# Two-layer hybrid attention encoder: order of score matmuls and transposes in the differential attention

### What is the reference?

```python
def block(args):
    qb, bi = args
    qpos = bi * BLOCK + jnp.arange(BLOCK, dtype=jnp.int32)
    bias = table[:, t5_bucket(kpos[None, :] - qpos[:, None])]
    sc = jnp.einsum('bqhmd,bkhmd->bmhqk', qb, k).astype(jnp.float32) * scale + bias[None, None]
    p = jax.nn.softmax(sc, axis=-1)
    a = p[:, 0] - lam * p[:, 1]
    return jnp.einsum('bhqk,bkhd->bqhd', a.astype(v.dtype), v)
```

### What was edited?

The call that makes the second half of the first map's scores moves ahead of the last batch of transposes of the unit three before. Nothing else is altered.

```diff
                     on = n < UNITS
                     if on:
                         scores(n, 0, 0)
+                        scores(n, 0, 1)
                     turns(n - LAG - 1, 3)
-                    if on:
-                        scores(n, 0, 1)
                     products(n, 0)
                     turns(n - LAG, 0)
                     if on:
```

### Where does the old version spend its time?

How to read it: one execution, slowest core, us unless ns; L and a number is a source line. 1 busy time by engine, 2 the same in 40 slices (tenths; PEclk the granted TensorE clock), 3 DMA queues, 4 the chain that set the end, 5 groups by cost and what they waited for, 6 DMA issues and landing times. The chain is left out here.

```text
span 4090.5 us, 51527 instructions
## 1 busy us (share of the span) xinstructions
PE 3788.4 (93%) x19002; PEld 2626.4 (64%) x19002; DVE 2234.5 (55%) x3991; ACT 1657.8 (41%) x2882; POOL 2488.2 (61%) x1393
## 2 busy tenths in 40 slices
PE   8999999999989899789889999999999898997898
PEld 8788774555546565558787897755555465655587
DVE  3012135555569999675430021255555699996754
ACT  3112104333358888661031121033333588886610
POOL 1221326877769999755512213277777699997555
PEclk9999999999989999999989999999999899999999
DMA  5333534342220222325353335323322202223353
GB/s 178 124 138 117 169 115 109 78 101 64 57 56 1 56 56 52 91 83 184 130 177 124 129 120 152 130 57 75 75 65 57 56 1 56 56 52 90 88 181 129
DMA packets 179680, 391.38 MB, mean 96 GB/s; under 512 B 17854, under 2 KB 98984, under 8 KB 167784
## 3 DMA queue, kind: packets, MB, share of 16 engines
q1 hardware_dynamic: 178568, 386.70, 33.9%
q10 hardware_dynamic: 864, 1.41, 0.2%
HBM read 254.88 MB, written 135.67 MB: 95 GB/s over the span
## 5 line engine op out<-in xcount | busy, mean ns | idle before, releaser
L1279 POOL TENSOR_TENSOR mla_sum_pool<-mla_sum_pool,mla_probs 128x1024 f32<-128x1024 f32 (+1 forms) x336 | 777.9, 2315 | 207.0 <-ACT mla_probs L1240 182.2
L1297 DVE TENSOR_REDUCE carry_row_max<-psum 128x1 f32<-128x512 f32 x688 | 474.4, 690 | 413.6 <-PE psum L1112 409.1
L1240 ACT ACTIVATE mla_probs<-psum 128x1024 f32<-128x1024 f32 x384 | 373.3, 1021 | 693.6 <-PE psum L1149 686.4
L1545 ACT ACTIVATE diff_probs<-psum,diff_shift 128x1024 f32<-128x1024 f32 x512 | 566.1, 1111 | 195.3 <-DVE diff_shift L1620 189.7
L1613 DVE TENSOR_REDUCE diff_row_max<-psum 128x1 f32<-128x1024 f32 x512 | 612.5, 1218 | 52.5 <-PE psum L1480 38.3
L1492 PE MATMUL psum<-ident,diff_probs 128*128 128x128 f32 x2048 | 329.8, 284 | 107.1 <-DVE diff_turned L1647 72.6
L624 PE MATMUL psum<-in_x_hi,in_w_hi 128*128 128x512 f32 x1024 | 404.5, 395 | 2.7 <-ACT in_mla_val L733 2.7
L624 PE MATMUL psum<-carry_firsts,in_w_hi 128*128 128x512 f32 x1024 | 404.8, 395 | 0.0
L624 PE MATMUL psum<-in_x_hi,in_w_lo 128*128 128x512 f32 x1024 | 401.6, 392 | 0.0
L1492 PEld LDWEIGHTS psum<-ident,diff_probs 128*128 128x128 f32 x2048 | 215.8, 141 | 285.5 <-issue 188.5
L1162 PE MATMUL psum<-mla_probs,mla_v_op 128*64 128x512 f32 x1536 | 373.1, 607 | 0.0
(11 more groups left out here) (206 smaller groups left out, 7369.1 us busy)
## 6 DMA issues: line engine op xcount, KB each, us to landing
in_w_raw<-in_w_in SPq DMA_DIRECT2D x64, 512.0 KB, 3.9
split_d<-in_out SPq DMA_DIRECT2D x64, 512.0 KB, 2.6
raw_d<-in_out SPq DMA_DIRECT2D x32, 512.0 KB, 2.6
mq_d<-in_out SPq DMA_DIRECT2D x48, 256.0 KB, 3.4
mk_d<-in_out SPq DMA_DIRECT2D x48, 256.0 KB, 3.8
carry_firsts<-split_d SPq DMA_DIRECT2D x48, 256.0 KB, 7.9
carry_weights<-split_d SPq DMA_DIRECT2D x48, 256.0 KB, 7.7
carry_weights<-split_d SPq DMA_DIRECT2D x16, 768.0 KB, 17.7
```

The costliest lines, as they stand in the source:

```text
L1240: nc.scalar.activation(probs[:, s % RING, :].rearrange("p (a n) -> p a n", n=CH), psum[:, S0 + 2 * (s % 2):S0 + 2 * (s % 2) + 2, :], ACT.E ...
L1279: nc.gpsimd.tensor_tensor(acc, start, probs[:, s % RING, mine], ALU.add).then_inc(pool_added, 1)
L1297: nc.vector.tensor_reduce(row_max[:, u % 2, qb, n:n + 1], psum[:, sweep_bank(g), :], AX.X, ALU.max).then_inc(maxed, 1)
L1545: nc.scalar.activation(dst[:, half * HALF:(half + 1) * HALF].rearrange("p (a n) -> p a n", n=CH), banks(n, m, half), ACT.Exp, bias=shift[: ...
```

### How long did it take before?

| what | value |
|---|---|
| median of 3 runs (lowest, highest) | 4088.17 us (4086.8, 4090.68) |
| the profiled execution's own time | 4092.34 us |
| its span | 4090.5 us |
| mean granted TensorE clock | 0.977 |
| busy PE, DVE, ACT, POOL over the span | 3788.4, 2234.5, 1657.8, 2488.2 us |
| busy PE, DVE, ACT, POOL from 1400 to 1500 us (differential attention, layer 0) | 91.47, 91.25, 81.55, 97.14 us |
| idle before the maxima of line 1613, x512 | 52.5 us |
| idle before the transposes' weight loads, line 1492, x2048 | 285.5 us |

### What was predicted before the run?

The prediction took GpSimd, at about 7.8 us a unit, to bound the differential attention. The change removes no work, so its effect summed to 0 us over 128 units: 4088.5 us, range 4081 to 4099.

### What happened to the run time?

The edit cost 0.73% of the run time.

| what | before | after |
|---|---|---|
| median of 6 runs each, taken together (us) | 4091.67 (4086.8 to 4096.82) | 4120.68 (4117.72 to 4124.31) |
| ratio, 95% interval | 1 | 1.0073 [1.006, 1.0086] |
| span of the profiled execution (us) | 4090.5 | 4115.9 |
| mean granted TensorE clock | 0.977 | 0.978 |
| busy PE, DVE, ACT, POOL, 1400 to 1500 us | 91.47, 91.25, 81.55, 97.14 | 88.42, 88.38, 80.75, 94.34 |

The account below looks back on a forecast made before the run.

Parts of the forecast that it names:

- GpSimd set the pace at about 7.8 us a unit: Differential attention: GpSimd's four operations and hand-overs make a unit cost about 7.8 us, whatever TensorE's order.
- 7.69 us of work and 0.22 us of hand-over: GpSimd, each unit: four operations of 1.04, 2.38, 1.90 and 2.38 us, plus idle time between dependent operations.
- So the order on TensorE does not matter as long as GpSimd's input, the ratio of the two maps' sums, comes in time: TensorE's order in a unit: no effect while ratios arrive in time; sum over 128 units 0 us.
- The reserve of 1.04 us: GpSimd's input: in the timeline the ratio is ready at 1407.62 and taken up at 1408.66, 1.04 us later.
- The moved scores start some 0.3 us earlier: TensorE, first map's second half: scores start some 0.3 us earlier, VectorE's second maximum and the shift by as much.
- The next transposes, and VectorE's copy and maxima behind them, end 0 to 0.2 us later: Behind the moved scores: transposes and products end 0 to 0.2 us later; VectorE's next copy and maxima are not earlier.
- GpSimd's chain has none of this in it: GpSimd's operations in each unit: untouched by the shifts on TensorE and VectorE, so 0 us over 128 units.
- The way to a slower kernel: TensorE, ScalarE, VectorE loop grows 0.2 us a unit, uses up GpSimd's reserve: 4100 us; slower by over 0.2%: 0.18.

### Why was the prediction wrong?

The forecast was no change, 4088.5 us within 4081 to 4099; measured were 4120.68 against 4091.67 us, a ratio of 1.0073. The main cause: TensorE runs its program in order, and the change made it wait for an exponential of ScalarE ahead of four transposes that did not need it. With that wait alone added to the old order, and no matmul moved, the kernel took 4115.73 us against 4086.68, a ratio of 1.0067 of the full 1.0073.

- *GpSimd set the pace at about 7.8 us a unit.* Right for the kernel before, whose GpSimd took 7.83 us a unit (the prediction's own terms, 7.69 us of work and 0.22 us of hand-over, add up to 7.91): TensorE's transposes waited 94.3 us for its second addition, and leaving two of four products out at one place of the old order gained nothing (4088.73 against 4089.49 us).
- *So the order on TensorE does not matter as long as GpSimd's input, the ratio of the two maps' sums, comes in time.* The condition was the whole question, and it was answered with a reserve instead of a rate. The reserve of 1.04 us was real, but it was the state of one unit, not a margin a unit. Over the 64 units of a layer the kernel before took 7.86 us a unit, at GpSimd's rate; with half of one of GpSimd's operations left out it took 7.77 us, the rate of the other engines' loop: less than 0.1 us between the two that bound the stage.
- *The moved scores start some 0.3 us earlier.* They gained less: they began 0.20 and 0.36 us after the exponential that they need before, and 0.15 and 0.14 us after it in the changed kernel.
- *The next transposes, and VectorE's copy and maxima behind them, end 0 to 0.2 us later.* This is the step that failed. It followed the delay from a trace in which the rest stood still, and stopped there. In the changed kernel VectorE's copy waits 0.57 us for those transposes, and the maxima, the shift and the exponential behind it are late too; and that exponential is what the next unit's scores wait for. The delay is fed back every unit. (With the wait alone in the old order the lateness enters VectorE at the second maximum, which waits 0.86 us for its scores, against 0.50 us in the kernel before, and not at the copy; the cost is nearly the same.) The delay itself was read too small as well: before, the exponential ended 0.02 us (1411.28 against 1411.26 us) and in the unit ahead 0.18 us (1403.44 against 1403.26) after the transposes had begun, but the scores begin only 0.15 us after its end (1403.33 to 1403.48 in the changed kernel), which makes 0.17 and 0.33 us. The loop grew by 0.32 us a unit, from 7.77 to 8.09 (both with GpSimd lightened), and is now longer than 7.83.
- *GpSimd's chain has none of this in it.* True of its own four operations, whose durations stayed (2.36, 2.37, 1.89, 1.04 us), but its input is made in the loop. A unit went from 7.86 to 8.10 us, and 0.24 us times 63 distances times 2 layers is 30 us.
- *The way to a slower kernel: the loop grows by 0.2 us, uses up the reserve in half of each head, and costs 1.5 us in each of 8 heads, 4100 us.* The mechanism was this one and was given 0.18; its price does not follow from its own terms: 0.2 us in the 8 units of half a head are 1.6 us, and less the reserve of 1.04 us they are 0.56 us, which makes 4093 us and not 4100. Both factors were too small. The loop grew by 0.32 us, and the ratios came 7.86 us apart or more in every unit rather than in half of them, so the reserve was spent once, in the first head, and never came back.

Theories that fell: GpSimd's new wait for ScalarE (48.7 us) looked like the cause. With ScalarE's scaling put ahead of its copy, that wait fell to 3.7 us, the wait for the ratio rose from 46.2 to 72.3 us, and the kernel still took 4120.76 us. What the order of the matmuls adds beside the wait is about 0.04 us a unit by the traces (8.10 against 8.06 us for the wait alone), and the intervals of the two ratios overlap, so as a time of its own it isn't shown.

The Trainium skill, "PSUM — Partial Sum Buffer", section "Engine vs sequencer instructions", says that matmuls start and complete in program order. The trace agrees: the transposes behind the waiting scores started at 1404.50, 1.4 us after the copy that they needed had ended (1403.10). The Trainium skill's "Perfetto Trace Analysis", section "Optimization Strategy", says that the same gap repeating on the engine that should be saturated can mean too few buffers. It fits in part: the wait, 0.91 and 0.73 us in two units in a row, is for one of three pairs of banks, but the old order had the same three and did its transposes in that time.

### What carries over to other kernels?

Where an engine stands at 97% busy and another loop through several engines at nearly the same period, ask for both periods, not for today's slack: a reserve in one unit says nothing once the loop is slower by any amount in every unit. When an instruction moves ahead of another, move its waits in thought as well, and ask what stood in that time before: here four transposes hid the wait for an exponential. Then follow the delay round until it comes back to its start, since a wait of the busiest engine on a neighbour may be only where the lateness shows.

### What did the runs show that was not expected?

Lightening GpSimd by about 0.9 us of its 7.69 a unit won only 12 us in 128 units, 0.09 us each, because the next loop stood right behind it. And an average of 7.77 us hid that this loop was slower than GpSimd's 7.83 us in six of the 16 units of each head: GpSimd kept its pace over them on a reserve that the other units filled up again.
